# The two norms of the second block: raw transposes, with the row factors applied behind the products

**Trace summary.** One profiled execution on the slowest core, in us unless ns is written; L12 is line 12 of the kernel. 1 busy time (PEld: TensorE's weight loads), 2 busy tenths in 40 slices (PEclk: granted clock), 3 DMA queues, 4 the chain that ended last, 5 costly groups with the idle time before them and its releaser, 6 DMA issues.

```text
span 2279.8 us, 27033 instructions
## 1 busy us (share of the span) xinstructions
PE 2221.4 (97%) x10412; PEld 1844.3 (81%) x10412; DVE 1488.4 (65%) x1903; ACT 1038.5 (46%) x1353; POOL 98.9 (4%) x81
## 2 busy tenths in 40 slices
PE   5999999999999999999989999999999999999999
PEld 4878788878887788988868788877888888888887
DVE  7898778778877878556665555655555554555554
ACT  4544354444444445545454455444444344344442
POOL 0000000000000000000020200000100000000000
PEclk8999999999999999999989999999999999999999
DMA  9988577877896779545435554564666666666664
GB/s 349 379 330 291 170 269 270 308 263 286 297 312 214 293 252 330 184 132 174 167 128 205 154 175 142 168 194 152 189 185 186 194 186 192 193 185 193 187 188 143
DMA packets 139795, 501.92 MB, mean 220 GB/s; under 512 B 15633, under 2 KB 16145, under 8 KB 139153
## 3 DMA queue, kind: packets, MB, share of 16 engines
q1 hardware_dynamic: 139376, 499.99, 66.3%
q10 hardware_dynamic: 290, 0.21, 0.0%
HBM read 498.04 MB, written 2.10 MB: 219 GB/s over the span
## 4 chain that ended last, share of the span: by engine, by line
PE 88%; DVE 5%; DMA 3%; ACT 2%; issue 2%; POOL 1%; SPq 0%; DVEq 0%; ACTq 0%; POOLq 0%
PE ps L996 71%; PE ps L1007 7%; PE ps L1068 2%; PE ps L1021 2%; DMA raw<-in_ret_in 1%; PE ps L1060 1%; DVE wlo L1549 1%; DVE raw L1556 1%; DMA arena<-in_ret_in 1%; ACT whi L1241 1%; PE ps L1159 0%; POOL arena L1951 0%; DVE alo L1549 0%; PE ps L1136 0%; PE ps L1137 0%
## 5 line engine op out<-in xcount | busy, mean ns | idle before, releaser
L1549 DVE TENSOR_TENSOR wlo<-raw,whi 128x1024 fp32r<-128x1024 f32 (+1 forms) x711 | 864.4, 1221 | 585.4 <-ACT whi L1241 582.4
L1241 ACT ACTIVATE whi<-raw 128x1024 fp32r<-128x1024 f32 (+1 forms) x711 | 739.5, 1044 | 807.2 <-PE ps L996 651.9
L996 PE MATMUL ps<-whi,ahi 128*128 128x512 f32 x2482 | 788.0, 397 | 7.0 <-ACT whi L1241 4.0
L996 PE MATMUL ps<-wlo,ahi 128*128 128x512 f32 x2482 | 771.1, 390 | 4.8 <-DVE wlo L1549 4.7
L996 PE MATMUL ps<-whi,alo 128*128 128x512 f32 x2482 | 771.1, 391 | 0.0
L996 PEld LDWEIGHTS ps<-wlo,ahi 128*128 128x128 f32 x2482 | 466.1, 188 | 106.3 <-DVE wlo L1549 7.7
L996 PEld LDWEIGHTS ps<-whi,alo 128*128 128x128 f32 x2482 | 466.7, 188 | 98.4
L996 PEld LDWEIGHTS ps<-whi,ahi 128*128 128x128 f32 x2482 | 456.6, 189 | 99.6 <-ACT whi L1241 4.1
L1556 DVE SCALAR_TENSOR_TENSOR raw<-raw,arena 128x1024 f32<-128x1024 f32 x184 | 223.9, 1219 | 0.2
L1007 PE MATMUL ps<-whi,ahi 128*128 128x512 f32 x254 | 99.6, 392 | 0.0
L1007 PE MATMUL ps<-wlo,ahi 128*128 128x512 f32 x254 | 98.9, 389 | 0.0
(11 more groups left out here) (207 smaller groups left out, 1371.8 us busy)
## 6 DMA issues: line engine op xcount, KB each, us to landing
raw<-in_mlp SPq DMA_DIRECT2D x256, 512.0 KB, 4.2
raw<-in_ret_in SPq DMA_DIRECT2D x188, 512.0 KB, 5.0
raw<-in_ada_t SPq DMA_DIRECT2D x184, 512.0 KB, 5.0
raw<-in_in SPq DMA_DIRECT2D x80, 512.0 KB, 4.3
raw<-in_ret_out SPq DMA_DIRECT2D x64, 512.0 KB, 4.9
raw<-in_mla_in SPq DMA_DIRECT2D x48, 512.0 KB, 4.6
raw<-in_mla_out SPq DMA_DIRECT2D x32, 512.0 KB, 3.7
raw<-in_out SPq DMA_DIRECT2D x32, 512.0 KB, 4.1
```

The costliest lines, as they stand in the source:

```text
L996: mm = e.matmul(acc_[:, :], (ahi, alo, ahi)[m][:, slot, kb, tb * P:(tb + 1) * P], parts[m][:, chunk(n)], start=first and m == 0, stop=False)
L1241: e.activation(high(i)[:, 0:ncol], raw_of(n)[:, 0:ncol], ACT.Copy).then_inc(*s_hi.up(i))
L1549: e.tensor_tensor(low(i)[:, 0:ncol], raw_of(n)[:, 0:ncol], high(i)[:, 0:ncol].bitcast(F32), ALU.subtract).then_inc(*s_lo.up(i))
```

**Starting point.**

| what | value |
|---|---|
| median of three runs | 2282.96 us (2281.33 to 2284.13) |
| the profiled execution's own time | 2281.51 us |
| its span in the trace | 2279.8 us |
| mean granted TensorE clock | 0.99 of full speed |
| TensorE busy with matmuls | 2221.4 us, 97% of the span |
| VectorE busy | 1488.4 us, 65% |
| ScalarE busy | 1038.5 us, 46% |
| GpSimd busy | 98.9 us, 4% |

**Task.**

```python
def rms_norm(x, g):
    y = x * lax.rsqrt(jnp.mean(x * x, axis=-1, keepdims=True) + EPS)
    return y * g

# end of first_block
x = x + gate * ((jax.nn.silu(g) * o) @ w_out)     # MLA's output product
x = rms_norm(x, final_norm_g)
# second_block
h = rms_norm(x, attn_norm)                         # "h2" in the kernel
p = h @ w_in                                       # 2048 x 5376
a_u, a_v, b_b, b_c, b_x, q, k, v = jnp.split(p, PROJ_SPLITS, axis=-1)
...
x = x + jnp.concatenate([y_a, y_b, y_c], axis=-1) @ w_out
h = rms_norm(x, mlp_norm)                          # "h3" in the kernel
x = x + jnp.square(jax.nn.relu(h @ w_mlp_in)) @ w_mlp_out
```

**Modification.** For "h2" and "h3" the pieces of `x` are turned as they are, by TensorE transposes against the identity (the helper `turn`, L1068, used elsewhere in the kernel), and the gains go in with the split as before. The first four of the eight turns are put among the blocks of the last product ahead of the norm, since they need only the first half of its columns; the other four stand behind blocks of the next product. The squares become side jobs. The rows' factors are applied where the next product's results leave PSUM, as the `scale` of the ScalarE copies and as a scalar operand on VectorE. The two diagonals and the two `drain()` calls ahead of the norms go.

```diff
+    def raw_at(src, slot, k2, scale):
+        bank = take()
+        do("raw_turn", src, k2, bank)
+        split_at(src, slot, 2 * k2, bank, (scale, 2 * k2))
+    def raw_turns(src, slot, g, scale):
+        return [lambda k2=k2: raw_at(src, slot, k2, scale) for k2 in range(4 * g, 4 * g + 4)]
+    def squares(src, g):
+        def two(tb):
+            for n in range(2):
+                do("square", src, tb, 2 * g + n)
+        return [lambda: two(0), lambda: two(1)]
...
             gemm(("mla_out", half, g), half, ("z", half), range(8, 16) if half == 0 else range(0, 8), 1024,
-                 residual(1, "mla_out", half, g, "h2" if half else None), 1 + g)
-        drain()
+                 residual(1, "mla_out", half, g), 1 + g)
+            if half:
+                side += [None] + raw_turns("h2", 0, g, "gg") + squares("h2", g)
         if half == 0:
+            drain()
             do("final_g")
+            do("gg")
-    do("norm_pair")
-    for k2 in range(2):
-        norm_at("h2", 0, k2, "gg")
-    side += [lambda k2=k2: norm_at("h2", 0, k2, "gg") for k2 in range(2, 8)]
+    side += [lambda: do("norm_pair"), None]
     side += [lambda tb=tb, c=c: do("final_x", tb, c) for tb in range(2) for c in range(2)]
...
-        gemm(("out2", g), 1, "y2b", order, 1024, add_x(("out2", g), g, "h3"), 1 + g)
-    drain()
-    do("norm_diag", "h3")
-    for k2 in range(2):
-        norm_at("h3", 0, k2, "mlp_g")
-    side += [lambda k2=k2: norm_at("h3", 0, k2, "mlp_g") for k2 in range(2, 8)]
+        gemm(("out2", g), 1, "y2b", order, 1024, add_x(("out2", g), g), 1 + g)
+        side += [None] + raw_turns("h3", 0, g, "mlp_g") + squares("h3", g)
+    side.append(lambda: do("rstd", "h3"))
...
+            def raw_turn(src, k2, bank):
+                for tb in range(2):
+                    w.wait_ge(*s_vec.on(("res_add", "mla_out", 1, k2 // 4, tb, k2 // 2 % 2) if src == "h2" else
+                                        ("x_add", ("out2", k2 // 4), tb, k2 // 2)))
+                turn((src, 2 * k2), bank, [x[:, tb, (2 * k2 + i) * P:(2 * k2 + i + 1) * P] for i in range(2) for tb in range(2)])
...
             def move(name, got, moves):
                 w.wait_ge(*s_vec.on(("final_x", 1, 1)))
+                w.wait_ge(*s_pool.on(("rstd", "h2")))
...
-                            t = e.activation(dst[tb], ps[b][:, cs], ACT.Copy)
+                            t = e.activation(dst[tb], ps[b][:, cs], ACT.Copy, scale=row_factor("h2", tb))
...
-                    e.activation(u[:, g % 2, tb, chunk(n)], ps[b][:, :], ACT.Relu).then_inc(*s_act.up(("u_out", g, n, tb)))
+                    e.activation(u[:, g % 2, tb, chunk(n)], ps[b][:, :], ACT.Relu, scale=row_factor("h3", tb)).then_inc(*s_act.up(("u_out", g, n, tb)))
...
-                e.tensor_tensor(zz[:, tb, cs], zz[:, tb, cs], ps[bx][:, xs], ALU.mult).then_inc(*s_vec.up(("z2", part, tb)))
+                e.scalar_tensor_tensor(out=zz[:, tb, cs], in0=ps[bx][:, xs], scalar=row_factor("h2", tb), in1=zz[:, tb, cs], op0=ALU.mult, op1=ALU.mult
+                                       ).then_inc(*s_vec.up(("z2", part, tb)))
```

More of the change, by code:

```diff
@@ L302, in mod_at @@
         give(bank, "act" if k2 % 2 else "vec", ("mod_at", src, k2))
-    def norm_at(src, slot, k2, scale):
-        split_at(src, slot, 2 * k2, norm_turn(src, k2), (scale, 2 * k2))
+    def raw_at(src, slot, k2, scale):
[9 more added lines that the diff above has]
+        return [lambda: two(0), lambda: two(1)]
     def turn_first(k2):
@@ L649, in schedule, with add_x @@
     side += [None] + [lambda f=f: conv_turn(f) for f in range(6)]
-    def add_x(name, g, summed=None, final=False):
+    def add_x(name, g, final=False):
         def evac(got):
@@ L656, in evac @@
                     give(got[n, tb], "vec", ("x_add", name, tb, 2 * g + n))
-                    if summed:
-                        do("square", summed, tb, 2 * g + n)
         return evac
@@ L880, in fused_blocks, with row_factor @@
         SUMS = {"h0": 0, "h1": 16, "h2": 32, "h3": 16}
+        def row_factor(src, tb):
+            o = {"h2": 58, "h3": 26}[src] + tb
+            return stat[:, o:o + 1]
         def rotary(p):
@@ L1211, in u_turn @@
                 turn((("u", g), g % 2 * 8 + 2 * j), bank, rows_of(u[:, g % 2], j))
-            walk(dict(opening=opening, block=block, tail=tail, block_t=block_t, krope=krope, gate_row=gate_row, norm_turn=norm_turn, qk_turn=qk_turn,
+            walk(dict(opening=opening, block=block, tail=tail, block_t=block_t, krope=krope, gate_row=gate_row, norm_turn=norm_turn, raw_turn=raw_turn, qk_turn=qk_turn,
                       ret_scores=ret_scores, ret_values=ret_values, ret_turn=ret_turn, c_turn=c_turn, kr_rows=kr_rows, kr_turn=kr_turn,
@@ L1512, in cx_out @@
                 w.wait_ge(*s_turn.on(("qk2", 5)))
-                e.activation(zz[:, tb, cs], bc[:, c_cols], ACT.Copy).then_inc(*s_act.up(("gate2", part, tb)))
+                e.activation(zz[:, tb, cs], bc[:, c_cols], ACT.Copy, scale=row_factor("h2", tb)).then_inc(*s_act.up(("gate2", part, tb)))
                 if part:
                     w.wait_ge(*s_mm.on((name, 1, tb)))
-                    e.activation(bb[:, tb, 0:512], ps[got[1, tb][0]][:, :], ACT.Copy).then_inc(*s_act.up(("b0", tb)))
+                    e.activation(bb[:, tb, 0:512], ps[got[1, tb][0]][:, :], ACT.Copy, scale=row_factor("h2", tb)).then_inc(*s_act.up(("b0", tb)))
             def conv_turn(f, bank, after):
@@ L1529, in u_out @@
             def u_out(got, g):
+                w.wait_ge(*s_pool.on(("rstd", "h3")))
                 if g >= 2:
@@ L1608, in diagonals, with mean @@
                     e.tensor_scalar(dg[:, tb, :], ident[:, :], r[:, tb:tb + 1], None, ALU.mult).then_inc(*s_vec.up(("diag", src, tb)))
+            def mean(src, o):
+                w.wait_ge(*s_vec.on(("sums", src)))
+                e.tensor_scalar(stat[:, o + 10:o + 12], stat[:, o + 8:o + 10], 1.0 / D, EPS, ALU.mult, ALU.add).then_inc(*s_vec.up(("mean", src)))
             def norm_diag(src):
@@ L1613, in norm_diag, with rstd @@
                     mean_square(src, o)
+                mean(src, o)
+                w.wait_ge(*s_pool.on(("rstd", src)))
+                diagonals(src, stat[:, o + 10:o + 12], {"h0": None, "h1": "h0"}[src])
+            def rstd(src):
+                o = SUMS[src]
+                mean_square(src, o)
                 w.wait_ge(*s_vec.on(("sums", src)))
-                e.tensor_scalar(stat[:, o + 10:o + 12], stat[:, o + 8:o + 10], 1.0 / D, EPS, ALU.mult, ALU.add).then_inc(*s_vec.up(("mean", src)))
-                w.wait_ge(*s_pool.on(("rstd", src)))
-                diagonals(src, stat[:, o + 10:o + 12], {"h0": None, "h1": "h0", "h3": "h2"}[src])
+                mean(src, o)
             def mod_at(src, slot, k2, layer, bank, after):
@@ L1827, in mla_values, with gg @@
                 t.then_inc(*s_vec.up(("mla_z", g, tb)))
+            def gg():
+                e.tensor_tensor(stat[:, 0:16], col("final_g", 0, 16), col("attn_g", 0, 16), ALU.mult).then_inc(*s_vec.up("gg"))
             def norm_pair():
@@ L1836, in norm_pair @@
                 e.scalar_tensor_tensor(out=r2, in0=stat[:, 56:58], scalar=1.0 / D, in1=r2, op0=ALU.mult, op1=ALU.add).then_inc(*s_vec.up("r2 mean"))
-                e.tensor_tensor(stat[:, 0:16], col("final_g", 0, 16), col("attn_g", 0, 16), ALU.mult).then_inc(*s_vec.up("gg"))
-                w.wait_ge(*s_pool.on("r2"))
-                diagonals("h2", r2, "h1")
             def final_x(tb, c):
@@ L1934, in vector_program @@
                       heads_out=heads_out, qr_rope=qr_rope, scores=scores, mla_rden=mla_rden, mla_values=mla_values,
-                      norm_pair=norm_pair, final_x=final_x, head_norm=head_norm, head_scale=head_scale, gating=gating,
+                      gg=gg, rstd=rstd, norm_pair=norm_pair, final_x=final_x, head_norm=head_norm, head_scale=head_scale, gating=gating,
                       mixture=mixture, cx_out=cx_out, conv_turn=conv_turn, x_add=x_add))
@@ L1951, in power, with root @@
                 e.tensor_tensor(dst, dst, mhalf[:, 0:dst.shape[-1]], ALU.pow).then_inc(*s_pool.up(event))
-            def rstd(dst, src, n, event):
+            def root(dst, src, n, event):
                 e.tensor_scalar(dst, src, 1.0 / n, EPS, ALU.mult, ALU.add).then_inc(*s_pool.up(("mean", event)))
@@ L1967, in ret_values @@
                     w.wait_ge(*s_act.on(("yn", p - 1, h, 1)))
-                rstd(bs[:, :, 8], bs[:, :, 7], 1, ("ret_rstd", p, h))
+                root(bs[:, :, 8], bs[:, :, 7], 1, ("ret_rstd", p, h))
             def c_zero():
@@ L1976, in c_rstd @@
                 w.wait_ge(*s_act.on(("c_sq", 1, 1)))
-                rstd(st1[:, 4:8], st1[:, 0:4], 512, "c_rstd")
+                root(st1[:, 4:8], st1[:, 0:4], 512, "c_rstd")
             def square(src, tb, c):
@@ L1990, in norm_pair @@
                 w.wait_ge(*s_vec.on("r2 mean"))
-                power(stat[:, 58:60], "r2")
```

(7 more changed lines are left out.)

**Outcome.** New time over old: 0.9888, so faster.

| what | before | after |
|---|---|---|
| median, four runs each | 2282.14 us (2280.76 to 2284.13) | 2256.47 us (2255.22 to 2258.34) |
| ratio after to before | | 0.9888, 95% interval 0.987 to 0.9905 |
| the profiled execution's own time | 2281.51 us | 2258.34 us |
| its span in the trace | 2279.8 us | 2256.6 us |
| TensorE matmuls recorded | 10412 | 10348 |

The medians lie 25.7 us apart. The profiled execution after is the longest of its four, and its last product ahead of "h2" began 2.8 us later than in the trace of before. In the part ahead of it the change moves only one small product of gains, 0.17 us on VectorE, for which nothing waits.

The account below looks back on a forecast made before the run. TensorE was taken as the bound: 30.41 - 7.04 = 23.4 us less at the norms, plus 4.1 us for squares, made 27.5 us (2255.5 us); half a microsecond off for new waits gave 2256 us, range 2252 to 2264 us.

Parts of the forecast that it names:

- the whole stretch that the two norms cost there: TensorE around "h2" and "h3": 17.91 and 12.50 us beyond six weight blocks each, removable except 7.04 us of turns.
- the factors ride on copies that are there already: Where the next product's results are evacuated: the scales ride on evacuations already there; no separate size was given.
- The turns' own price: On TensorE at both norms: sixteen turns stay, at 0.44 us each, 7.04 us.
- half of the turns can be made one product earlier: At both norms: half the turns need only columns done one product earlier, so the next product can begin at once.
- The squares as side work: Last product ahead of "h2": a 2.33 us split wait and a block of 4.50 instead of 2.72 us go, 4.1 us.
- half a microsecond for new small waits: Taken off the expected gain of 27.5 us for new small waits; no place named.
- The way to the other side: ScalarE and VectorE splits late by 4.1 us at seven or more jobs: all given back, ending near 2288 us.

**Why the prediction was right, and which term was off.**

The forecast was 2256 us and the kernel took 2256.47 us. That it is within half a microsecond is partly luck: the forecast took 27.0 us off a median of 2282.96 us, while the medians now lie 25.7 us apart and the kernel before has 2282.14 us, so two small errors offset each other.

The main cause of the gain is that the rows' factors no longer stand between two products on TensorE. The forecast took the whole stretch that the two norms cost there, 17.9 and 12.5 us before the change, as removable but for the turns themselves. In the trace after, the next product's first block follows its predecessor at the matmuls' own pace. With the wait for the factors put back, and with it only the last squares that the factors need, the kernel took 2270.6 us, 14.1 us more, where 25.7 us had been gained: waits of 9.4 and 2.7 us, and two blocks slowed by 2.6 us. Measured between the same places in the traces it lost 14.3 of 26.0 us. The moved squares do not explain this, as all squares put back without the wait cost 4.8 us. That the factors ride on copies that are there already also holds: ScalarE was busy for 1038.5 us before and 1039.2 us after, VectorE for 1488.4 and 1489.8 us.

The turns' own price was given as 0.44 us each, 7.0 us for sixteen. With the same turns made by float32 matmuls they took 0.89 us, and the kernel 2262.4 us, 5.9 us more (6.7 us in the traces). So the cheaper form is another part of the gain, and what remains of the turns lies on TensorE's path, as the forecast had it. The Trainium skill, "TensorE: Matmul & The Clock Gate", section "Part 4: PE-mode transpose", has about 275 ns for one 128x128 transpose in bf16 within a kernel; the float32 transposes of `x` in this trace have a median of 272 ns, close to that, and four in a row take 0.44 us.

That half of the turns can be made one product earlier was taken as the reason why the next product can begin at once. That holds: with none of them early the kernel took 2261.47 us, 5.0 us more, although TensorE no longer needed any factor. It then waited 2.95 us for the low part of its input, which stood behind residual adds on VectorE. In the traces it lost 6.0 us, apart from 1.3 us of lower clock behind a wait that the change does not touch. This overlaps with the first cause, for a wait for the factors hides it.

The squares as side work, that is as small jobs behind later blocks, were to give 4.1 us more, the 2.33 us wait for a weight split and the slower block behind it. Both are gone from the trace after. With the squares put back alone the kernel took 2261.24 us, 4.8 us more, though not where the forecast had seen it: 0.97 us at the old place, and 1.89 us with a block slowed by 2.05 us behind the last product. Before the change the last squares ended at 1174.4 us, within TensorE's wait for the diagonals up to 1176.2 us, so nothing was to be seen of them there.

The parts undone one at a time, factors 14.1, turns 5.9 and squares 4.8 us, add up to 24.8 us of 25.7, but this is no proof that they share out the gain: each may hold up to 1.2 us of drift between the measurements, and some 3.9 us of the squares' cost lie where a wait for the factors would hide them. The early turns overlap in the same way. That the factors are the largest part is shown; the exact shares are not.

One term was too small: half a microsecond for new small waits. The forecast's terms without it make 27.5 us; the stages of the traces gave 26.0 (17.3 of 18.5 in the stage of the first norm, 8.7 of 9.0 in that of the second). In the first stage 1.2 us came back: the first early turn began 0.4 us late, as it waited for a residual add, and a weight's low part came late, behind residual adds on VectorE, so that a turn with its block took 3.86 us where the next took 3.21. The way to the other side, splits late at seven or more jobs, did not come: there was one new wait for a split, of 0.4 us. Its sum was also a little off: seven times 4.1 us would have led to about 2284 us, and the 2288 us that were named take eight.

**What to carry to other kernels.**

A factor of a whole row need not be there before a product of that row: apply it where the result leaves PSUM, and the reduction that it waits for leaves the path. That alone is not enough if the product's first input still comes late: look for the part of the input that is finished one product earlier, and prepare it there. Jobs that wait for another engine, like squares behind a product on GpSimd, belong where their inputs have long been ready, or they hold up whatever stands behind them on the same engine.

**What the runs showed of the hardware.**

A short wait of TensorE can cost about its own length again, or nothing, and its length alone does not tell which. One and the same wait of 3.1 to 3.3 us, for a weight's low part between the two norms, stands in all six traces. The same matmuls behind it took 3.78 us at a granted clock of 1.00, the level of 2.4 GHz, in the kernel with the squares put back; 5.21 us at 0.70, a mean of both levels, in the changed kernel; and 6.47 us at 0.55 in the kernel with no early turns. The table by windows (us, busy time of each engine, granted clock, DMA share, GB/s), in this order:

```profile
1284.39:1288.17 3.78, 3.78 (x18) 3.13 (x19) 3.35 (x3) 1.19 (x2) 0.00 (x0) 1.00 0.65 220
...
1281.38:1286.59 5.21, 5.21 (x18) 4.19 (x19) 3.36 (x3) 1.18 (x2) 0.00 (x0) 0.70 0.75 259
...
1283.52:1289.99 6.47, 6.47 (x19) 5.16 (x19) 3.48 (x4) 1.63 (x2) 0.00 (x0) 0.55 0.79 267
```

At the norms, too, waits of like length were followed by different clocks. Behind 1.89 us of waiting (the squares put back) the clock was 0.64, and a block took 4.77 us in place of 2.72. Behind 2.95 us (no early turns) it was 0.50, which is the level of 1.2 GHz, and a block took 5.49 us. Behind 2.7 us (the second norm of the kernel that waits for the factors) it was 1.00, and two blocks took 5.76 us in place of 5.44. The last two as windows:

```profile
1167.42:1172.90 5.48, 5.48 (x13) 4.21 (x14) 4.13 (x5) 0.11 (x1) 1.92 (x2) 0.50 0.25 67
...
1550.81:1556.57 5.76, 5.76 (x26) 4.73 (x27) 3.33 (x3) 1.72 (x2) 0.00 (x0) 1.00 0.50 174
```

VectorE's operations with two inputs in SBUF took longer while GpSimd worked. In the timeline after, first VectorE, then GpSimd:

```profile
1168.35 0.68 DVE L1784 TENSOR_TENSOR x<-x,arena 128x512 f32<-128x512 f32 x1
1169.13 0.69 DVE L1776 TENSOR_TENSOR arena<-ps,arena 128x512 f32<-128x512 f32 x1
1169.74 1.22 DVE L1784 TENSOR_TENSOR x<-x,arena 128x512 f32<-128x512 f32 x1
...
1173.40 5.68 DVE L1569 TENSOR_TENSOR wlo<-raw,whi 128x1024 fp32r<-128x1024 f32 x3
```

```profile
1169.11 1.30 POOL L2017 TENSOR_TENSOR arena<-x,arena 128x512 f32<-128x512 f32 x1 [15.13 <-DVE x L1784]
...
1172.96 3.90 POOL L2017 TENSOR_TENSOR arena<-x,arena 128x512 f32<-128x512 f32 x2 [0.62 <-DVE x L1784]
```

The same residual add takes 0.68 us ahead of GpSimd's product and 1.22 us when it falls into it, and three low parts 5.68 us where one takes 1.23 us over the kernel. The add that reads PSUM kept its 0.69 us. The Trainium skill, "SBUF — State Buffer", section "🔬 SBUF: two separate sides", says that a VectorE operation with two SBUF inputs and a GpSimd one that reads SBUF lock a shared pair of ports against each other, so that the one that starts first holds it for its whole instruction and the other is blocked. The longer times of just these forms agree with it: two of GpSimd's products at 1.30 us and three low parts at 1.23 us are 6.3 us one after another, and together they took 6.1 us, from 1172.96 to 1179.08 us. No run here takes GpSimd's products away, so the cause itself is not shown by an experiment.
